# A gate group moved into a forget slab, and another moved ahead of a gate's transposes

### What is the reference?

```python
u = rmsnorm(h, pre_norm_w[layer])
p = jnp.einsum('bsd,de->bse', u, w_in[layer])
lru_x, lru_gate, q, f_raw, v, hgrn_gate = jnp.split(p, split_at, axis=-1)
xc = causal_depthwise_conv(lru_x, conv_w[layer], conv_b[layer])
y_lru = rg_lru(xc, ...) * jax.nn.silu(lru_gate)
f = lb + (1.0 - lb) * jax.nn.sigmoid(f_raw.astype(f32))
o = hgrn2_chunked(heads(jax.nn.silu(q)), heads(1.0 - f), heads(v), heads(jnp.log(f)))
o = rmsnorm(o, hgrn_gnorm_w[layer]...).reshape(bsz, seq, D_HGRN)
y_hgrn = o * jax.nn.silu(hgrn_gate)
y = jnp.einsum('bsm,md->bsd', jnp.concatenate([y_lru, y_hgrn], axis=-1), w_out[layer])
h = h + rmsnorm(y, post_norm_w[layer])
```

### What was edited?

`slab` can run a function between its two halves. The fourth gate group (`gate_group(3)`) goes from ahead of the fourth forget slab (`slab("F", 3)`) to between that slab's halves. The fifth gate group (`gate_group(4)`) goes from behind the transposes of the second gate to ahead of them. Nothing changes on the other engines.

```diff
-                def slab(name, i):
+                def slab(name, i, between=None):
 
                     g, n = JOB[name, i], PAIR[name, i // 2]
...
                             if g == 2 and half == 0 and k == KD - 2:
                                 square_sums()
+                        if between and half == 0:
+                            between()
                     ins.then_inc(prod_done, 1)
...
                 slab("F", 2)
                 keys_t(1, (keys_by_token_ready, 1))
                 state(0, st0, (quarter_read, 2))
-                gate_group(3)
-                slab("F", 3)
+                slab("F", 3, lambda: gate_group(3))
                 keys_t(2, (keys_by_token_ready, 2))
                 state(1, st0, (state_read, 1))
                 slab("F", 4)
                 keys_t(3, (keys_by_token_ready, 3))
                 state(2, st0, (state_read, 2))
+                gate_group(4)
                 transposed(GT[1], (gate_silu_ready, 2), (keys_by_token_ready, 4))
-                gate_group(4)
                 slab("F", 5)
                 keys_t(4, (hgrn_gate_ready, 1))
                 state(3, st0, (state_read, 3))
```

### What does the profiler show before the change?

How to read it: one execution, slowest core, us unless ns; L and a number is a source line. 1 busy time by engine, 2 the same in 40 slices (tenths; PEclk the granted TensorE clock), 3 DMA queues, 4 the chain that set the end, 5 groups by cost and what they waited for, 6 DMA issues and landing times.

```text
span 416.8 us, 4656 instructions; the slowest of 8 cores (414.7 to 416.8 us)
## 1 busy us (share of the span) xinstructions
PE 405.4 (97%) x1910; PEld 335.0 (80%) x1910; DVE 230.1 (55%) x243; ACT 246.6 (59%) x229; POOL 56.3 (14%) x99
## 2 busy tenths in 40 slices
PE   8999999999999999999999989989999999999994
PEld 7887888888888888888888768878888888888673
DVE  2797986495696239457145141542515639364762
ACT  4694679556995387792467827474576317206611
POOL 0003680020020101002401112012000100000000
PEclk9999999999999999999999999999999999999998
DMA  7974929558259467525798996867935318726201
GB/s 207 322 233 156 191 52 227 133 102 300 58 87 215 148 151 168 127 58 109 208 189 242 220 260 163 226 112 216 246 83 151 66 36 253 252 103 205 98 0 50
DMA packets 11109, 66.94 MB, mean 161 GB/s; under 512 B 1616, under 2 KB 1616, under 8 KB 4944
## 3 DMA queue, kind: packets, MB, share of 16 engines
q0 software_dynamic: 7488, 50.33, 50.4%
q1 hardware_dynamic: 3456, 16.30, 12.4%
q10 hardware_dynamic: 144, 0.00, 0.0%
HBM read 66.11 MB, written 0.52 MB: 160 GB/s over the span
## 4 chain that ended last, share of the span: by engine, by line
PE 88%; DMA 9%; ACT 1%; issue 1%; DVE 0%; DVEq 0%; SPq 0%; ACTq 0%
PE prod L1328 29%; PE prod L1340 21%; PE mix L1389 10%; PE mix L1340 7%; PE prod L1275 6%; DMA hi<-pairs 5%; PE prod L1521 4%; DMA lo<-pairs 3%; PE mix L1328 3%; PE prod L1516 2%; PE prod L1414 2%; PE mix L1427 1%; DMA R<-xT 1%; PE mix L1405 1%; PE mix L1398 1%
## 5 line engine op out<-in xcount | busy, mean ns | idle before, releaser
L1328 PE MATMUL prod<-xh,hi 128*128 128x512 f32 x208 | 81.3, 391 | 0.0
L1328 PE MATMUL prod<-xh,lo 128*128 128x512 f32 x208 | 81.0, 389 | 0.0
L1328 PE MATMUL prod<-xl,hi 128*128 128x512 f32 x208 | 80.9, 389 | 0.0
L562 ACT ACTIVATE lo<-hi 128x2048 fp32r<-128x2048 f32 x22 | 41.8, 1908 | 43.6 <-DMA hi<-pairs 43.6
L1340 PE MATMUL prod<-hi,xh 128*128 128x512 f32 x128 | 50.5, 394 | 0.0
L1340 PE MATMUL prod<-lo,xh 128*128 128x512 f32 x128 | 49.9, 390 | 0.0
L1340 PE MATMUL prod<-hi,xl 128*128 128x512 f32 x128 | 49.8, 389 | 0.0
L1328 PEld LDWEIGHTS prod<-xh,lo 128*128 128x128 f32 x208 | 39.0, 188 | 8.2
L1328 PEld LDWEIGHTS prod<-xh,hi 128*128 128x128 f32 x208 | 39.1, 188 | 8.0
L1328 PEld LDWEIGHTS prod<-xl,hi 128*128 128x128 f32 x208 | 39.1, 188 | 8.0
L419 POOL DMA_DIRECT2D lo<-pairs x22 | 19.0, 881 | 130.5 <-ACT lo L562 130.5
(11 more groups left out here) (236 smaller groups left out, 727.7 us busy)
## 6 DMA issues: line engine op xcount, KB each, us to landing
hi<-pairs POOLq DMA_DIRECT2D x22, 1024.0 KB, 8.1
lo<-pairs POOLq DMA_DIRECT2D x22, 1024.0 KB, 9.7
WO<-w_out SPq DMA_DIRECT2D x4, 2048.0 KB, 10.7
gwh<-gates POOLq DMA_DIRECT2D x4, 512.0 KB, 8.5
gwl<-gates POOLq DMA_DIRECT2D x4, 512.0 KB, 6.1
raw<-pairs SPq DMA_DIRECT2D x3, 512.0 KB, 16.3
XC<-xT SPq DMA_DIRECT2D x3, 512.0 KB, 13.0
I<-xT SPq DMA_DIRECT2D x2, 512.0 KB, 8.6
```

Of the source, the lines that this page charges most:

```text
L562: A(lo[i][:], hi[i][:], ACT.Copy, scale=-1.0).then_inc(minus_high, 1)
L1328: ins = M(product(g)[:, half * HALF:(half + 1) * HALF], w[:, i % 2, k], u[:, half, k], start=(first and k == 0), stop=(last and k == KD - 1))
```

### How long did it take before?

| what | before |
|---|---|
| time, median of 3 runs | 419.99 us |
| the profiled execution's own time | 418.54 us |
| its span, slowest core (core 5) | 416.8 us |
| spans of the eight cores | 414.7 to 416.8 us |
| TensorE matmul busy | 405.4 us (97%) |
| ScalarE busy | 246.6 us (59%) |
| VectorE busy | 230.1 us (55%) |
| chain that ended last | PE 88%, DMA 9%, ACT 1% |
| high part of a pair, issue to landing | 8.1 us median |
| low part of a pair, issue to landing | 9.7 us median |

### What did the forecast say?

The prediction took TensorE as the limit: 4.2 us of waits won less 1.1 us given back is 3.1 us on the core read, about 2.7 us on the slowest, for 417.3 us, between 416.0 and 419.0.

### What happened to the run time?

About level: a run takes 0.44% more time than it did.

The changed kernel takes 422.0 us at the median of 20 runs, against 419.83 us for 20 runs of the kernel before. The ratio is 1.0044, with a 95% interval of 1.0033 to 1.0055: about 1.8 us slower, where 2.7 us faster had been forecast. Every median here is of all runs, while the ratios leave out the slow ones (three of each kernel in this pair), in which the cores of one die showed a lower clock. The profiled execution of the kernel before, at 418.54 us, lies near the low end of its runs, so the two profiles differ by more (3.6 us) than the two kernels.

A forecast was written before the change was run, and what follows sets the result against it.

The forecast's parts named there:

- TensorE is the limit: From 150 us to the end TensorE waits only 4.2 us in all, all of it where the order is changed.
- the forecast gain: Over the whole kernel: net 3.1 us on the core read, about 2.7 us on the slowest core.
- the moved gate group would find both its low parts landed: Fourth gate group, between the fourth forget slab's halves: starts at about 237.8, ends at 243.2, no low-part waits, 2.7 us won.
- the slowest core gains 2.7 us: Other cores wait less before, 3.0 us on the second slowest, and keep the same new wait, leaving about 2.7 us.
- the fifth gate group would cover the transposes' wait: Ahead of the second gate's transposes: the group's 5.5 us hides their wait for ScalarE's key copy, up to 1.5 us more.
- the fourth head's decayed keys would be 1 to 1.5 us late: Next load issued some 2.2 us later, delaying ScalarE's negation and key copy; VectorE finishes these keys at about 268.8, not 267.6.
- a new wait of about 1 us: TensorE asks for the fourth head's decayed keys at 267.7 instead of 270.4 and waits about 1 us for them.
- the sum: Waits of 4.2 us won, less 1.1 us given back, make 3.1 us net on the core read.
- Later loads move with TensorE, some earlier: Loads after the two delayed ones: they shift along with TensorE, some earlier; no cost was given for them.
- The named way to the other side: Both delayed loads land 4 to 5 us late, keys slip, the new wait eats 3 to 4 us; about 420.5 us.
- The chance of 0.05 for slower: Whole kernel: chances of 0.86 faster, 0.09 the same and 0.05 slower.

### Why was the prediction wrong?

The main cause of the outcome: the fourth gate group, moved into the slab, runs later, and each of its halves returns one of the four weight buffers. The load into the first went out 4.5 us later on core 5 and 5.9 us on core 3, that into the second 2.4 and 3.8 us later (0.7 us of core 3's is its later start). With the loads late, ScalarE stands before them in its fixed order, and the key chain of the next head stands in line behind ScalarE. TensorE got ahead of that chain and waited for decayed keys, 3.2 to 5.6 us a core in two places, where all its waits in that stretch had been 1.8 to 4.2 us. Behind the longer waits its clock then fell to half for some microseconds. Holding the two loads back alone, with no matmul moved, cost about 4 us (ratio 1.0101, 1.0036 to 1.0166), though it held them some 1.9 us longer than the change did. Moving two negations on ScalarE behind the key copy and sigmoid, with the loads as late and the matmuls as moved, took the loss away (419.65 us against 419.68 us before).

Point by point:

- That TensorE is the limit and that its waits stand where the order changes was right as a reading. It hid that the loads and ScalarE's chain were only just ahead of TensorE: the seventh head's keys were ready 1.2 us before it came for them on core 3, and 0.06 us on core 5, the core that was read, and the forecast gain was larger than either.
- That the moved gate group would find both its low parts landed, for 2.7 us, was right: the stretch became 2.3 us shorter on core 3 and 3.3 us on core 5, and the waits for low parts were gone on all eight cores.
- That the slowest core gains 2.7 us did not follow from the terms. Core 6, with a span of 415.6 us, had one wait of 1.8 us; less the new wait of 1.1 us it would have been left at 414.9 us, only 1.9 us under the slowest core's 416.8.
- That the fifth gate group would cover the transposes' wait, for up to 1.5 us, was right. That move alone made the kernel 0.28% faster (0.05% to 0.52%).
- That the fourth head's decayed keys would be 1 to 1.5 us late, with a new wait of about 1 us, had the mechanism and mis-sized it. The load went out 2.4 us later, but ScalarE's negation of it began 3.1 us later on core 5, the keys were 2.2 us late there and 3.1 us on core 3, and the wait was 1.05 to 2.7 us. I had counted a shift of the issue by 2.2 us, with 0.7 to 1.2 us of it absorbed. On core 5 that much was absorbed (0.85 us, ScalarE's idle time before the key copy), but the landing slipped by 0.7 us more than the issue, behind a first load that was itself 4.5 us late and that the sum left out. On core 3 only 0.25 us was absorbed.
- "Later loads move with TensorE, some earlier" is the step that failed, and with it the sum, which ended at the fourth head's keys. The fourth value pair's load did go out sooner, by up to 4.6 us, but on seven of the eight cores its negation, which waits for the landing, began later, by up to 5.0 us. The third value pair, behind which the seventh head's key chain stands on ScalarE, was negated 0.7 us earlier on core 2 and 4.8 us later on core 7. On core 3 ScalarE began each later negation 3.3 to 4.4 us later than before (0.7 us of it the core's later start), down to that of the third value pair (305.77 against 301.81). On cores 2 and 4 that pair came at most 0.7 us earlier (304.08 against 304.73, 303.10 against 303.17). TensorE came to the eighth slab 1.2 us ahead of its old time on core 3 and 3.3 to 3.7 us ahead on cores 4 and 2, and met a second wait, 0.5 to 3.9 us over the eight cores, for the seventh head's keys. The sum had put that wait at nothing, without a reason.
- The sum had no term for the clock. A wait of 2.35 us on core 5 was followed by half clock (0.72 granted over the 6 us that begin with the wait) and cost about 1.7 us more: from these transposes to the next head's took 21.30 us, against 19.64 us on core 3 at full speed. One of 3.88 us on core 3 was followed by 2.8 us of loss at 0.43 us a matmul in place of 0.23. The profile before already had this: on core 2 a wait of 1.85 us was followed by some eight matmuls at 0.43 us. The Trainium skill, "TensorE: Matmul & The Clock Gate", Part 1, names 1.2 GHz as the clock of an idle array and 2.4 GHz as that of a busy one. The trace agrees: 0.43 us is 512 columns at 1.2 GHz, and the usual 0.227 us is a little more than 512 columns at 2.4 GHz.
- The named way to the other side, that both delayed loads land 4 to 5 us late and the time ends at 420.5 us, was near in kind: late loads, late keys. The negations behind the two loads began 1.2 and 3.1 us late on core 5 and 3.9 and 3.3 us on core 3, less than the 4 to 5 us named, and the time came out 1.5 us worse, since that way had neither the second wait nor the clock. The chance of 0.05 for slower was far too low for a change that moves buffer returns back in a stretch where the DMA engines were hardly ever free (DMA shares of 1.02, 0.72 and 0.98 on core 5 in three stretches from 237 to 268 us).

Splitting the group, so that the first buffer returns as early as before and the second as late as in the changed kernel or later, gave 420.43 us against 420.65 us, no difference. So the loss is gone once the first load, whose lateness the sum left out, goes out on time. The waits for the seventh head's keys, 0.7 to 3.1 us, stayed and kept the gain away. How much of the loss each of the two waits takes on each core, and how much the clock, was not separated further.

### What carries over to other kernels?

A wait that is filled by moving a consumer back is paid by whatever that consumer releases: before counting it as won, follow each buffer it returns, the first as well as the last, through the next load, the engine that stands in order before that load, and what is queued behind it on that engine. A gain ahead of a chain with less slack than the gain turns into a wait unless the chain moves earlier too, so look up the slack of each later hand-over first, on every core: a hand-over without a wait can have none left, as the 0.06 us on core 5 here. Where an in-order engine waits for a transfer that nobody needs soon, put that wait behind the work on the short chain: here that alone was worth the whole loss.

### What did the hardware show that was not expected?

A wait of 1.9 to 4 us on TensorE can cost most of its own length again in clock. Behind the 3.88 us on core 3 the first ten 128x512 matmuls of the values ran 0.43 us apart, where 0.23 us is usual, before full speed came back. Not every such wait is followed by this: the profile before has waits of 1.7 to 1.9 us on all eight cores at the same place, and only cores 2 and 6 show a granted clock of 0.83 from 237 to 247 us, the others 1.00.

A load issued right behind another landed much later than one issued alone. On core 3 the fourth value pair's high part was issued alone at 276.61 in the kernel before and negated at 282.17, 5.6 us later. In the changed kernel it was issued at 274.88, 0.5 us behind a low part, and negated at 286.53, 11.7 us later, although it went out 1.7 us sooner. The two issues in the changed kernel:

```profile
274.34 0.85 POOL L419 DMA_DIRECT2D lo<-pairs  x1 [14.50 <-ACT lo L562]
274.88 0.88 POOL L412 DMA_DIRECT2D hi<-pairs  x1
```

The Trainium skill, "DMA: Bandwidth & Descriptors", section "Issuing engines are not separate DMA queues", says that all transfers of a core run on the same 16 DMA engines and interleave; the trace agrees, with the 5.6 and 11.7 us above. So a load that is issued earlier need not land earlier.
